# A decoder layer on eight cores: FFN2 with one down phase, FFN1 in three blocks

### What does this kernel compute?

```python
# x: (4, 2048, 2048) float32; D_FF = 5632 = 44 chunks of 128
def swiglu_ffn(x, w_gate, w_up, w_down):
    h = jax.nn.silu(x @ w_gate) * (x @ w_up)
    return h @ w_down

x = layer_norm(ALPHA * x + 0.5 * swiglu_ffn(x, w1_gate, w1_up, w1_down), ln1_g, ln1_b)   # FFN1
u = x @ w_in + b_in                       # q, k, v and the input of the convolution
mixed = concat([attention(q, k, v), conformer_conv(conv_in)]) @ w_out + b_out
x = layer_norm(ALPHA * x + mixed, ln2_g, ln2_b)
x = layer_norm(ALPHA * x + 0.5 * swiglu_ffn(x, w2_gate, w2_up, w2_down), ln3_g, ln3_b)   # FFN2
```

### What was edited?

FFN2 keeps all 44 chunks of gated activations on chip (`h2[0]` to `h2[43]`), in places that the residual rows `r` and other tiles leave. Its down phase comes once, after all gate and up products. It goes by quarters q of the columns and by parts k of the chunks (14, 14, 14, 2), with the eight row tiles in the eight PSUM banks, each summed over all four parts; the down weights come by part and quarter. The add, squares and LayerNorm 3 follow; rows 7 and 8 pass through two small buffers `pb` in the first three quarters. FFN2 has one temporary less (up's 2,2 takes the place of 2,1), and the LayerNorm 2 residual steps are spread over m = 2 to 17. FFN1 has 3 blocks (9, 8, 5 pairs), a down ring of two slots of 18 chunks in place of three of 12, and 9 residual buffers, which share their room with the temporaries.

```diff
-FFN1 = Feed(1, 2, 288, list(range(9)), list(range(1, 9)) + [0], [6, 6, 5, 5], order1())
-FFN2 = Feed(2, 1, 512, list(range(1, 9)), list(range(1, 9)), [6, 6, 5, 5], order2())
-NR = 6
+FFN1 = Feed(1, 2, 288, list(range(9)), list(range(1, 9)) + [0], [9, 8, 5], order1())
+FFN2 = Feed(2, 1, 512, list(range(1, 9)), list(range(1, 9)), [22], order2())
+NR = 9
+
+PARTS = ((0, 14), (14, 28), (28, 42), (42, 44))
+
+
+def down2_order():
+    o = [(q, k, t) for q in range(3) for k in range(4) for t in range(1, 9)]
+    return o + [(3, k, t) for k in range(4) for t in (1, 2)] + [(3, k, t) for t in range(3, 9) for k in range(4)]
...
-        dr1 = sb("dring1", [128, 3, 12, 512], BF16, at["Y"] + 36864)
-        dl1 = sb("dlast1", [128, 4, 10, 512], BF16, at["Y"] + 36864)
+        dr1 = sb("dring1", [128, 2, 18, 512], BF16, YB)
+        dl1 = [sb(f"dlast1_{q}", [128, 10, 512], BF16, MY + 23040 if q == 0 else YB + 10240 * (q - 1)) for q in range(4)]
...
+            def down2():
+
+                PE.wait_ge(prod, FFN2.last_prod(20))
+                for q, k, t in down2_order():
+                    w, landed = d2_of(q, k)
+                    PE.wait_ge(landed, (q, k))
+                    b = t - 1
+                    if k == 0:
+                        take(b)
+                    c0, c1 = PARTS[k]
+                    for c in range(c0, c1):
+                        if c == 42:
+                            PE.wait_ge(prod, FFN2.last_prod(21))
+                        i = e.matmul(bank[b][:, :], h2[c][:, (t - 1) * 128:t * 128], w[:, c - c0, :], start=(c == 0), stop=(c == 43))
+                    give(b, i, ("dp", q, k, t), (down, (2, q, t)))
...
-                if 1 <= m <= 8 and s == "B3":
-                    res_mean(2, m, rowG2, (row_in[0], ("g", 2)))
-                if 1 <= m <= 8 and s == "A4":
-                    res_root(2, m, rowB2, (row_in[2], ("b", 2)))
-                if x in FFN2.ends and FFN2.ends[x] < 3:
-                    add_block(FFN2, FFN2.ends[x])
+                if s == "B3" and 2 <= m < 18:
+                    if m % 2 == 0:
+                        res_mean(2, m // 2, rowG2, (row_in[0], ("g", 2)))
+                    else:
+                        res_root(2, m // 2, rowB2, (row_in[2], ("b", 2)))
...
             def load_down(fb, q):
...
+                if fb == 2:
+                    POOL.wait_ge(mm, ("down", 1, 1, 3, FFN1.tiles[-1]))
+                elif L < 2:
+                    POOL.wait_ge(mm, ("plain", 1, 1, 3))
+                    POOL.wait_ge(xc, (1, 1, "S7"))
+                else:
+                    POOL.wait_ge(mm, ("down", 1, (L - 2) // 4, (L - 2) % 4, FFN1.tiles[-1]))
...
+            def load_down2(q, k):
+                dst, landed = d2_of(q, k)
+                if k < 3 and q == 0:
+                    POOL.wait_ge(mm, last_key(FFN2, 41 + k))
+                elif k == 3 and q < 2:
+                    POOL.wait_ge(prod, FFN2.last_prod(21))
+                else:
+                    POOL.wait_ge(mm, ("dp", q - 1 if k < 3 else q - 2, k, 8))
+                c0, c1 = PARTS[k]
+                landed.by(e.dma_start(out=dst[:], in_=wd_d[2][q, :, c0:c1, :]), (q, k))
...
-            pieces(FFN1)
+            pieces(0)
+            pieces(1)
```

More of the change, by code:

```diff
@@ L84, in __init__ @@
         self.blocks = blocks
-        self.pair0 = [sum(blocks[:i]) for i in range(5)]
+        self.pair0 = [sum(blocks[:i]) for i in range(len(blocks) + 1)]
         self.order = order
-        self.ends = {(2 * self.pair0[fb + 1] - 1, npair - 1, "A4"): fb for fb in range(4)}
+        self.last = len(blocks) - 1
+        self.ends = {(2 * self.pair0[fb + 1] - 1, npair - 1, "A4"): fb for fb in range(len(blocks))}
     def block_of(self, n):
-        return max(b for b in range(4) if self.pair0[b] <= n)
+        return max(b for b in range(len(self.blocks)) if self.pair0[b] <= n)
     def chunk(self, n, i):
@@ L201, in one_pass @@
         o_in = [sig(f"o_in{s}", 16) for s in range(14)]
-        d_in = [sig(f"d_in{s}", 16) for s in range(4)]
+        d_in = [sig(f"d_in{s}", 16) for s in range(6)]
+        d2_in = [sig(f"d2_in{s}", 16) for s in range(5)]
+        pb_in = [sig(f"pb_in{s}", 16) for s in range(2)]
+        pb_out = [sig(f"pb_out{s}", 16) for s in range(2)]
+        y_done = [sig(f"y_done{s}", 16) for s in range(2)]
         parked = sig("parked", 16)
@@ L272, in one_pass @@
+        YB = at["Y"] + 45824
+        hT1 = sb("hT1", [128, 18, T], BF16, MY)
         x1 = sb("x1", [128, 2, 7, 8, 288], BF16, at["R"])
[L273 to L276, removed]
@@ L287, in one_pass @@
+        tmp = {(1, p, v): sb(f"f1_{v}_{p}", [128, 288], F32, room1[i]) for i, (p, v) in enumerate(first_used)}
+        shared = {x: [s for s in range(NR) if rp_at[s] < room1[i] + 1152 and room1[i] < rp_at[s] + 2048] for i, x in enumerate(first_used)}
+        tmp |= {(2, 0, v): sb(f"f2_{v}", [128, 512], F32, at["Y"] + 7168 + 2048 * i) for i, v in enumerate(TMP[:8])}
         s_t = [sb(f"s{i}", [128, 4, 256], F32, Y1 + 4096 * i) for i in range(2)]
@@ L447, in product, with down_group @@
                     busy[b] = ((part, (f, m, p, "C22")),)
[L449 to L455, removed]
+            def down_group(fb, q, t, b):
+                nb = 2 * FFN1.blocks[fb]
+                s = 2 + q if fb == 2 else q % 2
+                w = dl1[q] if fb == 2 else dr1[:, s]
+                PE.wait_ge(d_in[s], (fb, q))
                 take(b)
@@ L472, in turn, with down1 @@
                     give(6 + half, i, ("turn", f, t, half), ((aff_a, aff_v)[half], (f, t)))
[L474 to L481, removed]
+            def down1(fb):
+                PE.wait_ge(prod, FFN1.last_prod(FFN1.pair0[fb + 1] - 2))
+                if fb < 2:
+                    for n, (q, t) in enumerate((q, t) for q in range(4) for t in FFN1.tiles):
+                        down_group(fb, q, t, n % 8)
                     return
-                for n, t in enumerate(F.last_tiles):
+                for n, t in enumerate(FFN1.last_tiles):
                     for q in range(4):
-                        down_group(F, fb, q, t, (4 * n + q) % (6 if F.f == 1 else 8))
-                        if F.f == 1 and n > 0 and q == 2:
-                            turn(1, F.last_tiles[n - 1])
+                        down_group(fb, q, t, (4 * n + q) % 6)
+                        if n > 0 and q == 2:
+                            turn(1, FFN1.last_tiles[n - 1])
             def ffn(F):
@@ L710, in ffn_step, with own @@
                 first = (f == 1 and m == 2) or m == 0
+                def own(v):
+                    if f == 1 and n == F.pair0[F.block_of(n)] and n:
+                        for s in shared[(p, v)]:
+                            ACT.wait_ge(rp_out[s], (36 * F.block_of(n) - NR + s))
                 def silu_of(i, j):
@@ L775, in affine, with last_block1, squares2 @@
                 aff_a.by(i, (f, t))
-            def last_block(F):
-                tiles = F.last_tiles
+            def last_block1():
+                tiles = FFN1.last_tiles
                 for n, t in enumerate(tiles):
                     for q in range(4):
-                        tile_square(2 * F.f - 1, t, q, (down, (F.f, 3, q, t)))
-                        if F.f == 1 and n > 0 and q == 2:
+                        tile_square(1, t, q, (down, (1, 2, q, t)))
+                        if n > 0 and q == 2:
                             affine(1, tiles[n - 1], xb, tiles[n - 1] * 128, C_LN1G, C_LN1B)
-                    tile_root(2 * F.f - 1, t)
+                    tile_root(1, t)
+            def squares2():
+                for q in range(4):
+                    for t in range(1, 9):
+                        tile_square(3, t, q, (down, (2, q, t)))
+                        if q == 3:
+                            tile_root(3, t)
             silu_plain()
             ffn(FFN1)
-            last_block(FFN1)
+            last_block1()
             def ev_q(j, g):
@@ L892, in act_program @@
             ffn(FFN2)
-            last_block(FFN2)
+            squares2()
         def dve_program():
@@ L952, in ffn_step, with own @@
                 S4, S45 = tmp[(f, p, "S4")], tmp[(f, p, "S45")]
-                C21, C12, C22 = (tmp[(f, p, ("u" if up else "g") + v)] for v in ("21", "12", "22"))
+                n21, n12, n22 = (("u" if up else "g") + v for v in ("21", "12", "22"))
+                if f == 2 and up:
+                    n22 = n21
+                C21, C12, C22 = tmp[(f, p, n21)], tmp[(f, p, n12)], tmp[(f, p, n22)]
+                def own(v):
+                    if f == 1 and n == F.pair0[fb] and n:
+                        for s in shared[(p, v)]:
+                            DVE.wait_ge(rp_out[s], (36 * fb - NR + s))
                 def h_at(i, j):
@@ L1374, in load @@
                 if i < 4:
[L1375 removed]
+                    POOL.wait_ge(prod, FFN1.last_prod(21))
                 else:
@@ L1399, in load_out, with load_down @@
```

(95 more changed lines are left out.)

205 lines of the change are left out of this document (100 added, 105 removed).

### What did one profiled run look like?

How to read it: one execution, slowest core, us unless ns; L and a number is a source line. 1 busy time by engine, 2 the same in 40 slices (tenths; PEclk the granted TensorE clock), 3 DMA queues, 4 the chain that set the end, 5 groups by cost and what they waited for, 6 DMA issues and landing times.

```text
span 2399.6 us, 38247 instructions; the slowest of 8 cores (2352.5 to 2399.6 us)
## 1 busy us (share of the span) xinstructions
PE 2219.4 (92%) x13640; PEld 1246.9 (52%) x13640; DVE 1311.6 (55%) x2325; ACT 543.3 (23%) x1332; POOL 127.1 (5%) x215
## 2 busy tenths in 40 slices
PE   5999999999998699999989998868989999998996
PEld 3775477746763477454655443323434444443442
DVE  1764266524652365688774568853256426624648
ACT  0220022101210122537554353110012001101113
POOL 1000000000000000000122100000000000000000
PEclk8999999999999899999999999989999999999998
DMA  9588858786588658344454933587957885796683
GB/s 162 84 137 155 230 84 131 122 201 152 93 145 181 127 93 160 135 117 96 84 121 106 192 54 75 139 164 149 202 115 139 149 219 107 134 208 150 112 240 141
DMA packets 98681, 336.20 MB, mean 140 GB/s; under 512 B 11072, under 2 KB 14144, under 8 KB 77376
## 3 DMA queue, kind: packets, MB, share of 16 engines
q0 software_dynamic: 24912, 165.29, 41.9%
q1 hardware_dynamic: 73584, 168.46, 25.4%
HBM read 422.37 MB, written 76.62 MB: 208 GB/s over the span
## 4 chain that ended last, share of the span: by engine, by line
PE 58%; DMA 24%; DVE 8%; issue 5%; ACT 3%; SPq 1%; POOL 0%; DVEq 0%; ACTq 0%; POOLq 0%
PE ps L441 43%; DMA park<-rp 17%; PE ps L460 5%; PE ps L661 3%; DMA x1t<-xT 2%; PE ps L627 2%; DMA w<-w2g 2%; PE ps L532 1%; DMA rp<-park 1%; ACT junk L764 1%; DMA rowG<-rows 1%; DVE stt L1167 1%; DVE s L1182 1%; DMA park<-r 1%; SPq L1537 1%
## 5 line engine op out<-in xcount | busy, mean ns | idle before, releaser
L441 PE MATMUL ps<-x,w 128*128 128x288 bf16 (+1 forms) x5760 | 830.2, 306 | 62.6 <-DVE rp L1019 31.6
L441 PEld LDWEIGHTS ps<-x,w 128*128 128x128 bf16 x5760 | 567.1, 99 | 318.1 <-issue 81.9
L1019 DVE SCALAR_TENSOR_TENSOR rp<-ps,rp 128x512 f32<-128x512 f32 x204 | 141.1, 692 | 427.9 <-DMA rp<-park 312.1
L441 PE MATMUL ps<-M,w 128*128 128x512 bf16 x1408 | 315.6, 382 | 15.6 <-DVE w L939 15.6
L460 PE MATMUL ps<-dring,hT 128*128 128x512 bf16 x1224 | 268.1, 381 | 10.5 <-DVE rp L1019 10.3
L441 PEld LDWEIGHTS ps<-M,w 128*128 128x128 bf16 x1408 | 138.1, 98 | 186.8 <-issue 25.2
L460 PE MATMUL ps<-dring,h2b 128*128 128x512 bf16 x896 | 210.3, 381 | 0.0
L720 ACT ACTIVATE f_S<-ps 128x288 f32<-128x288 f32 (+1 forms) x128 | 60.7, 474 | 637.0 <-PE ps L441 633.3
L460 PEld LDWEIGHTS ps<-dring,hT 128*128 128x128 bf16 x1224 | 119.4, 98 | 158.2 <-issue 17.8
L714 ACT ACTIVATE f_g<-f_g 128x288 f32<-128x288 f32 (+1 forms) x192 | 92.2, 501 | 394.4 <-DVE f_g L974 365.2
L725 ACT ACTIVATE f_S<-ps 128x288 f32<-128x288 f32 (+1 forms) x128 | 60.7, 475 | 379.2 <-PE ps L441 373.8
(11 more groups left out here) (174 smaller groups left out, 2058.5 us busy)
## 6 DMA issues: line engine op xcount, KB each, us to landing
park<-rp SPq DMA_DIRECT2D x204, 256.0 KB, 7.0
rp<-park SPq DMA_DIRECT2D x168, 256.0 KB, 6.3
w<-w2g POOLq DMA_DIRECT2D x22, 1024.0 KB, 10.3
w<-w2u POOLq DMA_DIRECT2D x22, 1024.0 KB, 9.1
w<-w1g POOLq DMA_DIRECT2D x21, 1024.0 KB, 11.2
w<-w1u POOLq DMA_DIRECT2D x21, 1024.0 KB, 10.0
wring<-win POOLq DMA_DIRECT2D x26, 512.0 KB, 7.1
r<-park SPq DMA_DIRECT2D x13, 1024.0 KB, 17.8
```

Of the source, the lines that this page charges most:

```text
L441: i = e.matmul(bank[b][:, 0:F.width], w[:, k, :], x[:, k, :], start=(k == 0 and s in ("A1", "B1")), stop=(k == 7), skip_group_check=True)
L1019: down.by(e.scalar_tensor_tensor(dst, bank[at_bank[("down", F.f, fb, q, t)]][:, :], 0.5 / ALPHA, dst, ALU.mult, ALU.add, accum_out=acc_out ...
```

### How fast was the old version?

| | before |
|---|---|
| time, median of 3 (lowest to highest) | 2374.61 us (2360.84 to 2386.93) |
| profiled execution: time / span of its slowest core | 2400.67 / 2399.6 us |
| spans of the eight cores | 2352.5 to 2399.6 us |
| TensorE matmul busy | 2219.4 us (92%) |
| VectorE / ScalarE / GpSimd busy | 1311.6 (55%) / 543.3 (23%) / 127.1 us (5%) |
| DMA by queue: software / hardware | 165.29 MB, 41.9% / 168.46 MB, 25.4% of 16 engines' span |
| HBM read / written | 422.37 / 76.62 MB |
| chain that ended last | TensorE 58%, DMA 24%, VectorE 8%, issue 5% |
| stores `park<-rp` / fetches `rp<-park` | 204, 7.0 us / 168, 6.3 us from issue to landing |

### What was expected?

The prediction took TensorE, busy 92% of the span, to bound the kernel. Its terms 34 + 30 + 20 = 84 us came off 2374.6 to give 2291 us, range 2258 to 2332.

### What happened to the run time?

Faster: a run takes 4.3% less time than it did.

The changed kernel took 2329.15 us in the median of four executions (2272.34 to 2479.53), the kernel before 2379.82 us (2360.84 to 2386.93). In two of the four, one die ran at a lower granted clock (0.94 and less); the comparison leaves such executions out: the ratio is 0.9566, 95% interval 0.9465 to 0.9666, which is 103 us less, about 2276 us. The profiled execution took 2272.34 us.

The account below looks back on a forecast made before the run.

Parts of the forecast that it names:

- FFN2's down blocks: FFN2's three blocks before the last: dropping residual piece traffic and summing in PSUM gives back 34 of 36.9 us.
- FFN1's third down block: In FFN1, 18 or 16 matmuls to hide each piece behind and nine buffers give back 30 of 35.7 us.
- early FFN2: TensorE waits 24.4 us for gate weights; residual store waits and three down quarters leave that queue stretch, worth about 20 us.
- both last blocks: Last down blocks of FFN1 and FFN2, left out of the sum, as was FFN1's second block; no size given.
- The strongest way to the other side: FFN1's two-slot down ring: four quarters each 22 us late would give back 88 us, time about 2379 us.

Follow-up runs that it names:

- the three changes of order: Kernel before with first down quarters queued two products later, last gain and bias rows fetched earlier, FFN1's first pieces after the plain products; ratio 0.9858.

### Why was the prediction right in direction and range, and where its terms were wrong?

The forecast was 2291 us, in a range of 2258 to 2332, from three terms: 34 us from FFN2's down blocks, 30 from FFN1's third down block and 20 from early FFN2. The measured change is 103 us (ratio 0.9566), to about 2276. The main cause is FFN2: its stage fell from 912.8 to 837.3 us on the median of eight cores, 75 us, and the tail behind it from 22.2 to 12.9. Of that stage, 40 us came back where the LayerNorm 2 residual and the down weights had held up the early products, 31 in the three down blocks whose pieces went through DRAM, and 6 in the last block (each a median over the cores, so they add up only roughly).

**FFN2's down blocks: size right, reason half right.** The three blocks had lost 30.9 us over their matmuls (9.6, 8.2 and 13.1, medians), and the single down phase loses 0.2 in all. The forecast had 34 of 36.9 us from core 4, read between merged pieces of the chain of waits. That reading was too large, as the merged pieces start up to 11.7 us after the first product behind a block; by the start times of the matmuls core 4 had lost 25.0 us (10.9, 3.5 and 10.6). That 34 lies near the median of the eight cores is luck. The forecast gave the dropped traffic as the reason. But with nine buffers in place of six and the same bytes, the kernel before lost only 0.0, 0.0 and 2.5 us there, at a DMA share of 0.87 to 0.90, as before (0.87 to 0.89). The loss was the round trip of a buffer, a store and a fetch of 8.1 and 7.2 us (means in these blocks) through six buffers: with the add one piece every 2.7 us, where the matmuls of a piece take 2.6 or 2.2. For this term the activations did not have to stay on chip.

**FFN1's third block: the mis-sized term.** The 35.7 us came from core 4, the slowest core of one execution. It is a real loss there: with the stall just behind it the block lost 34.6 us by the start times, and FFN1 went from 977.5 us on the slowest core before to 939.2 on the slowest after. But counted in the same way six of the eight cores had lost 8.0 to 9.9 us, and FFN1 fell by 10.3 us on the median core. Since the slowest core sets the time, and which core loses varies between executions, this part shows in the time as more than its median: the spans spread over 47 us before (2352.5 to 2399.6) and over 12 after. The whole-kernel time also starts from a median of 2374.6 and not from the 2399.6 of that core, so a term taken from that core was too large for it. With six buffers put back into the changed FFN1, its blocks still lost nothing in the one execution: it is the 18 and 16 matmuls behind each piece that hide the round trip, not the added buffers. The reason given, little matmul work to hide a piece behind, was right; the size was not.

**Early FFN2: half of what came.** The forecast had 20 us, nearly TensorE's 24.4 us of waits for gate weights. The stage lost 43.2 us over its matmuls before and all 44 products lose 3.2 after: 40 us. The step that failed took the wait that was named after gate weights for the whole loss. Two causes share it. The LayerNorm 2 residual steps, packed into eight products, held VectorE back: put back dense in the changed kernel they cost 10.6 us, with the wait for VectorE's weight combinations back at 10.5 us on every core (9.4 in this stage before, none after). The rest is GpSimd's queue, which stood for residual stores and then sent a 1.5 MB down quarter ahead of the gate weights: queueing the quarters two products later, in the kernel before, gave 16.1 us. Waits put back without the quarters cost 4.5 us, but only the first came back at its old length. The remaining 13 us appear with the quarters present but no waits. Their bytes delay the gate weights: a load issued while a quarter was under way took 14.5 to 21.5 us to land, others of the same kernel 8.8 to 12.3, and TensorE waited 7.8 us for them against none. That the bytes make up all 13 us was not isolated, as the two kernels compared differ elsewhere too.

**What the sum left out.** The forecast named both last blocks as left out. FFN1's gave 3.3 us (14.3 over its matmuls before, 11.0 after); the tail and last block of FFN2 gave 9.3 and 6.4. Before, VectorE waited for the last gain row, which was fetched behind 8 MB of residual rows; the chain of waits of core 4:

```profile
2307.53 25.99 DMA rowG<-rows
2333.83 2.07 issue
```

It then had 8.2 us of work for each row tile against TensorE's 8.6 (40 matmuls), and took up the last piece 8.7 us after TensorE's last matmul. After the change TensorE spends 9.5 us on a tile (44 matmuls), the row is there, and VectorE is 1.4 us behind at the end; the work from there on fell from 13.5 to 11.5 us. Fetching the rows first in the kernel before cut the lag to 4.6 us and gave 10.5 of these 15.7; that the rest is the longer tile and the shorter end is argued. The start gave 5.3 us, mostly because the first residual pieces no longer compete with the inputs: deferring them in the kernel before gave 4.0. The two-sided error, FFN1 too large and these and early FFN2 too small, is why the total came out 15 us off and not more: that much of the hit is luck.

**The strongest way to the other side** was the ring of two down slots in FFN1, four reloads each 22 us late. It did not happen: both blocks lost 0.0 us on the median core. A small new cost appeared ahead of them: FFN1's products before the first block lose 4.5 us on the median core, up to 9.7, against 1.6, and on the slowest core the chain runs there through gate weights:

```profile
147.10 19.64 DMA w<-w1g
```

It was issued 13.2 us after the first down quarter of 2304 KB, and so beside its bytes; that this makes the 4.5 us was not tested.

The Trainium skill's page "Perfetto Trace Analysis", section "Identifying the Most-Contended Engine", warns that occupancy misleads for the 16 DMA engines. The runs agree: a share of 0.87 to 0.89 stood beside blocks that lost 3.5 to 10.9 us on core 4 of the kernel before, and 0.87 beside two blocks of the same kernel with nine buffers, which lost nothing.

How much of the gain needed the change at all: nine buffers in FFN2 and the three changes of order, with four down blocks and all their traffic, gave 53 of the 103 us (ratio 0.9777, 0.9731 to 0.9823). What they left behind on the median core is FFN1 (949.8 against 933.7 us), early FFN2 (27.5 against 3.2), the third block (4.3) and the tail (18.2 against 12.9), together 50 us, and the spans differ by 49 (2315.0 and 2265.7). In early FFN2 the quarters could hardly leave the stretch there, since the first down block needs them; that the change itself is the cure for this part is argued. Spreading the residual steps, worth 10.6 us in the changed kernel, was not tried in the kernel before.

### What carries over to other kernels?

Divide the round trip of a buffer (store landing plus fetch landing plus the operation) by the number of buffers, and compare it with the engine's work on one piece: if it is larger, add buffers or work for each piece before removing bytes. Take the landing times from the stretch itself: with six buffers 2.7 us a piece against 2.6 of matmuls lost 8 to 10 us in a block of 32 pieces, 2.4 to 2.5 lost under 2. On a queue that serves several streams, look at what stands behind each wait, as a wait with a large transfer behind it costs more than either. And take the size of a term from all cores, not from the slowest one of a single execution.

### What did the runs show of the hardware that was not expected?

- A DMA share of 0.87 to 0.90 with 202 to 216 GB/s in FFN2's down blocks left TensorE without any gap once nine buffers were in the ring.
- Loss under the same code varies by core and execution: FFN1's third down block lost 4.6 us on core 0 and 26.3 on core 4 of one execution; in another, with FFN1's blocks unchanged, cores 0 and 1 were the ones over 966 us. On the two cores that lost most in the first, stores of the block took 9.1 us to land and fetches 7.6, on the other six 6.8 to 7.1 and 6.2 to 6.5. Why they took longer is open.
- A 1 MB load of gate weights landed in 8.0 to 12.6 us where no down quarter was in FFN2's early queue, and in 15.9 to 21.9 when issued 0.6 us behind a 1.5 MB quarter on the same queue.
- The granted clock followed the gaps: 0.92 over the stretch of 113.4 us with 86.9 busy, 1.00 in the stages that ran through.
